# Attention heads of a two-layer decoder trunk in a new order: projection work between heads, values in two groups, activation tables ahead

**Profile.** The page is one execution under the profiler, slowest core; times in us unless marked ns, Lnnn a source line. Parts: engine busy times, 40 slices in busy tenths (PEclk is TensorE's granted clock), DMA queues, the critical chain, the costliest instruction groups (busy, mean ns, idle before and its releaser), DMA issues.

```text
span 1545.8 us, 18788 instructions
## 1 busy us (share of the span) xinstructions
PE 1492.7 (97%) x7076; PEld 1234.0 (80%) x7076; DVE 1202.7 (78%) x1182; ACT 961.6 (62%) x802; POOL 20.7 (1%) x28
## 2 busy tenths in 40 slices
PE   7998999999999999999999999999999999999994
PEld 7867888888858888888878888878888888888883
DVE  3864744446774788898888898889889889889886
ACT  5353544425533477777777777777777777777773
POOL 1000000000000000000000000000000000000000
PEclk9998999999997999999999999999999999999997
DMA  9433455545332289999989999999999999999990
GB/s 349 166 111 100 172 191 171 186 141 184 117 125 71 104 299 376 368 349 376 379 283 367 370 367 357 374 326 340 364 372 352 373 349 333 381 373 343 369 378 33
DMA packets 171346, 430.47 MB, mean 278 GB/s; under 512 B 6720, under 2 KB 23104, under 8 KB 154992
## 3 DMA queue, kind: packets, MB, share of 16 engines
q1 hardware_dynamic: 170256, 423.22, 76.4%
q0 software_dynamic: 992, 5.93, 1.0%
HBM read 428.08 MB, written 1.05 MB: 278 GB/s over the span
## 4 chain that ended last, share of the span: by engine, by line
PE 90%; DVE 5%; ACT 2%; issue 2%; DMA 0%; POOL 0%; DVEq 0%; ACTq 0%; POOLq 0%
PE bank L550 25%; PE bank L552 25%; PE bank L551 25%; PE bank L537 3%; PE bank L774 2%; PE bank L866 1%; PE bank L853 1%; PE bank L584 1%; PE bank L585 1%; PE bank L586 1%; PE bank L510 1%; ACT split L966 1%; DVE work L1584 1%; PE bank L693 1%; DVE x_tok L1210 1%
## 5 line engine op out<-in xcount | busy, mean ns | idle before, releaser
L1219 DVE TENSOR_TENSOR split<-ring,split 128x2048 fp32r<-128x2048 f32 (+1 forms) x397 | 899.2, 2273 | 221.3 <-ACT split L966 220.6
L966 ACT CAST split<-ring 128x2048 fp32r<-128x2048 f32 (+1 forms) x397 | 753.3, 1900 | 236.5 <-PE bank L552 236.3
L550 PE MATMUL bank<-split,xs 128*128 128x512 f32 (+3 forms) x1248 | 485.5, 389 | 9.0 <-DVE split L1219 6.4
L552 PE MATMUL bank<-split,xs 128*128 128x512 f32 (+3 forms) x1248 | 479.0, 384 | 0.0
L551 PE MATMUL bank<-split,xs 128*128 128x512 f32 (+3 forms) x1248 | 478.4, 383 | 0.0
L550 PEld LDWEIGHTS bank<-split,xs 128*128 128x128 f32 x1248 | 236.7, 190 | 52.5 <-DVE split L1219 7.6
L552 PEld LDWEIGHTS bank<-split,xs 128*128 128x128 f32 x1248 | 235.7, 189 | 44.9
L551 PEld LDWEIGHTS bank<-split,xs 128*128 128x128 f32 x1248 | 236.0, 189 | 41.9
L550 PE MATMUL bank<-split,hs 128*128 128x512 f32 x536 | 209.5, 391 | 1.4 <-DVE hs L1473 1.4
L552 PE MATMUL bank<-split,hs 128*128 128x512 f32 x536 | 208.6, 389 | 0.0
L551 PE MATMUL bank<-split,hs 128*128 128x512 f32 x536 | 208.6, 389 | 0.0
(11 more groups left out here) (200 smaller groups left out, 937.0 us busy)
## 6 DMA issues: line engine op xcount, KB each, us to landing
ring<-moe_gate SPq DMA_DIRECT2D x112, 1024.0 KB, 7.2
ring<-moe_up SPq DMA_DIRECT2D x112, 1024.0 KB, 7.3
ring<-moe_down SPq DMA_DIRECT2D x112, 1024.0 KB, 6.8
ring<-w_in SPq DMA_DIRECT2D x16, 1024.0 KB, 8.2
ring<-ffn_gate SPq DMA_DIRECT2D x11, 1024.0 KB, 5.1
ring<-ffn_up SPq DMA_DIRECT2D x11, 1024.0 KB, 5.0
ring<-ffn_down SPq DMA_DIRECT2D x11, 1024.0 KB, 5.1
ring<-w_out SPq DMA_DIRECT2D x8, 1024.0 KB, 4.7
```

What stands on the lines that cost most here:

```text
L550: mm(o, ah, hi[:, kk, cols], start=first and kk == 0, stop=False)
L552: r = mm(o, al, hi[:, kk, cols], start=False, stop=last and kk == k - 1)
L966: copy(run.parts(i)[0], run.raw(i)[:, 0:k * n].rearrange("p (k n) -> p k n", k=k)).then_inc(hi_ok, 1)
L1219: tt(lo, run.raw(i)[:, 0:k * n].rearrange("p (k n) -> p k n", k=k), hi.bitcast(F32), ALU.subtract).then_inc(lo_ok, 1)
```

**Starting point.**

| | us |
|---|---|
| median of 3 executions | 1549.98 (1549.79 to 1552.1) |
| the profiled execution, its own time | 1547.64 |
| its span in the profile | 1545.8 |
| TensorE busy | 1492.7 (97%) |
| VectorE busy | 1202.7 (78%) |
| ScalarE busy | 961.6 (62%) |
| mean granted TensorE clock | 0.981 |

**Computes.**

```python
for l in range(DEPTH):
    proj = x @ w_in[l]
    mq, mk, mv, mo, mi, mf, aq, ak, av, iq, ik, iw = jnp.split(proj, split_at, axis=-1)
    ...
    hm = mlstm_chunkwise(...)
    hm = head_norm(hm, ml_norm_g[l].reshape(ML_HEADS, ML_DIM)).reshape(bsz, s, ML_WIDTH)
    ml_out = (jax.nn.sigmoid(mo.astype(jnp.float32)) * hm).astype(x.dtype)
    ...
    at_out = dsa_attention(aq_r, ak_r, av_h, iq_r, ik_r, iw)
    mix = jnp.concatenate([ml_out, at_out], -1) @ w_out[l]
    x = layer_norm(ALPHA * x + mix, ln1_g[l], ln1_b[l])
    if l % 2 == 0:
        ffn = swiglu(x, ffn_w_gate[j], ffn_w_up[j], ffn_w_down[j])
    else:
        ffn = moe_ffn(x, moe_w_router[j], moe_b_router[j], moe_w_gate[j], moe_w_up[j], moe_w_down[j])
    x = layer_norm(ALPHA * x + ffn, ln2_g[l], ln2_b[l])
```

**Modification.** On TensorE the scores start between the mLSTM numerators, and the gate's projection (`o_half`) is done a token tile at a time between heads. The mLSTM half of `mix` is transposed after heads 1 and 2's values, and tile 0's part of the mLSTM half of the output projection (`ml_filler`, 24 of the 96 matmuls) is put between heads. The values are kept in two groups of four heads in banks 2 and 3, and the first group is scaled and transposed before the values of heads 6 and 7; the output projection now gathers in banks 4 to 7. The one clock-keeping matmul ahead of each head's transposes is gone. On ScalarE and VectorE the splits of `w_out` are moved: 0 and 1 ahead of the heads, 2 between them. VectorE's part of the mLSTM norm is cut in three, with the gating put later. ScalarE loads its activation tables by explicit calls: one set that holds both logarithm and exponential, and one for Silu.

```diff
-        MIX_TR = ((0, 0, 6), (1, 0, 6), (0, 1, 6), (1, 1, 7))
-        ML_BANK, PT_BANK = (6, 7, 0, 1), (3, 7)
+        ML_BANK, PT_BANK = (6, 7, 0, 1), (7, 6)
...
-                        keep_clock((12, 4)[t], (7, 0, 7)[stage - 1])
+                        keep_clock((12, 4)[t], 0)
...
-                for h in range(ML_H):
+                def numerators(h):
...
-                    if h >= 3:
-                        pe.wait_ge(sc_max[l], h - 2)
-                    elif h == 2:
-                        pe.wait_ge(o_ev[l], 1)
...
-                    elif h == 0:
-                        pe.wait_ge(o_ev[l], 2)
-                    keep_clock(1, PT_BANK[h % 2])
+                    elif h == 1:
+                        pe.wait_ge(var_ok[l], 2)
                     pe.wait_ge(sc_exp[l], h + 1)
                     for j in range(3):
                         i = tr(bank[PT_BANK[h % 2]][:, j * P:(j + 1) * P], probs[:, h % 3, j * P:(j + 1) * P], ident)
@@ -709,56 +704,109 @@
                 def values(h):
 
                     if h == 0:
-                        pe.wait_ge(mix_ml[l], 1)
+                        pe.wait_ge(o_ev[l], T)
                     pe.wait_ge(pt_ok[l], h + 1)
                     v = A_V + AT_D * (h // (AT_H // AT_KV))
-                    o = slice(h * AT_D, (h + 1) * AT_D)
+                    g, j = divmod(h, AT_H // 2)
+                    o = [bank[2 + g][:, t * SEQ + j * AT_D:t * SEQ + (j + 1) * AT_D] for t in range(T)]
                     pT = probsT[:, h % 3]
-                    mm(bank[4][:, o], pT[:, 0:P], att[:, 0, v:v + AT_D], start=True, stop=True)
-                    mm(bank[5][:, o], pT[:, P:2 * P], att[:, 0, v:v + AT_D], start=True, stop=False)
-                    mm(bank[5][:, o], pT[:, 2 * P:3 * P], att[:, 1, v:v + AT_D], start=False, stop=True
+                    mm(o[0], pT[:, 0:P], att[:, 0, v:v + AT_D], start=True, stop=True)
+                    mm(o[1], pT[:, P:2 * P], att[:, 0, v:v + AT_D], start=True, stop=False)
+                    mm(o[1], pT[:, 2 * P:3 * P], att[:, 1, v:v + AT_D], start=False, stop=True
                        ).then_inc(pv_mm[l], 1)
 
-                def mix_transposes(g):
-                    t, half, b = MIX_TR[g]
-                    for j in range(4):
-                        k = 4 * half + j
-                        i = tr(bank[b][:, j * P:(j + 1) * P], mix[:, t, k * P:(k + 1) * P], ident)
+                def ml_transposes(t):
+
+                    pe.wait_ge(mix_ml[l], 1)
+                    for k in range(4):
+                        i = tr(bank[4 + t][:, k * P:(k + 1) * P], mix[:, t, k * P:(k + 1) * P], ident)
                     i.then_inc(mtr_mm[l], 1)
 
-                for h in range(AT_H + 4):
-                    if h == 2:
-                        token_halves(l, c0 + N_IN + 2, bank[2:4], vo_mm[l], halves=(1,))
-                    if h < AT_H:
-                        scores(h)
-                    if 2 <= h < AT_H + 2:
-                        prob_transposes(h - 2)
-                    if h >= 4:
-                        values(h - 4)
-                    if h == 5:
-                        mix_transposes(0)
-                    if h == 8:
-                        pe.wait_ge(xs_lo, XS_MIX[l] + 1)
-                        mix_transposes(1)
-
+                def at_transposes(g):
+
+                    pe.wait_ge(mix_at[l], g + 1)
+                    pe.wait_ge(sc_max[l], AT_H - 1 + g)
+                    for k in range(2):
+                        for t in range(T):
+                            c = ML_W + (2 * g + k) * P
+                            i = tr(bank[g][:, k * SEQ + t * P:k * SEQ + (t + 1) * P], mix[:, t, c:c + P], ident)
+                    i.then_inc(mtr_mm[l], 1)
+
+                run = out_run(l)
+
+                def projected(t, q, c):
+
+                    return product(bank[4 + 2 * t + c][:, :], run, q,
+                                   lambda kk: [xs[:, m, 2 * q + kk, t * P:(t + 1) * P] for m in range(2)], 2,
+                                   slice(c * CH, (c + 1) * CH), q == 0, q == 3)
+
+                def ml_filler(c):
+
+                    for q in range(2):
+                        pe.wait_ge(lo_ok, run.count(q + 1))
+                        projected(0, q, c)
+
+                def o_half(t):
+                    token_halves(l, c0 + N_IN + 2, bank[2:4], vo_mm[l], halves=(1,), tiles=(t,))
+
+                numerators(0)
+                numerators(1)
+                scores(0)
+                numerators(2)
+                scores(1)
+                numerators(3)
+                o_half(0)
+                prob_transposes(0)
+                scores(2)
+                o_half(1)
+                prob_transposes(1)
+                scores(3)
+                prob_transposes(2)
+                scores(4)
+                values(0)
+                prob_transposes(3)
+                scores(5)
+                values(1)
+                ml_transposes(0)
+                prob_transposes(4)
+                scores(6)
+                values(2)
+                ml_transposes(1)
+                prob_transposes(5)
+                scores(7)
+                values(3)
+                pe.wait_ge(xs_lo, XS_MIX[l] + 1)
+                ml_filler(0)
+                prob_transposes(6)
+                values(4)
                 pe.wait_ge(xs_lo, XS_MIX[l] + 2)
-                run = out_run(l)
-                for q in range(4):
-                    if q == 2:
-                        pe.wait_ge(xs_lo, XS_MIX[l] + 4)
-                    pe.wait_ge(lo_ok, run.count(q + 1))
-                    for g in range(4):
-                        t, c = divmod(g, 2)
-                        i = product(bank[g][:, :], run, q,
-                                    lambda kk: [xs[:, m, 2 * q + kk, t * P:(t + 1) * P] for m in range(2)], 2,
-                                    slice(c * CH, (c + 1) * CH), q == 0, q == 3)
-                        if q == 3 and g < 3:
-                            i.then_inc(op_mm[l], 1)
+                ml_filler(1)
+                prob_transposes(7)
+                values(5)
+                at_transposes(0)
+                values(6)
+                values(7)
+                for q in range(2):
+                    for c in range(2):
+                        i = projected(1, q, c)
                     i.then_inc(w_read, 1)
-                    if q == 0:
-                        pe.wait_ge(mix_at[l], 1)
-                        mix_transposes(2)
-                        mix_transposes(3)
+                pe.wait_ge(xs_lo, XS_MIX[l] + 3)
+                pe.wait_ge(lo_ok, run.count(3))
+                for c in range(2):
+                    projected(0, 2, c)
+                at_transposes(1)
+                for c in range(2):
+                    i = projected(1, 2, c)
+                i.then_inc(w_read, 1)
+                pe.wait_ge(xs_lo, XS_MIX[l] + 4)
+                pe.wait_ge(lo_ok, run.count(4))
+                for c in range(2):
+                    projected(0, 3, c).then_inc(op_mm[l], 1)
+                for c in range(2):
+                    i = projected(1, 3, c)
+                    if c == 0:
+                        i.then_inc(op_mm[l], 1)
+                i.then_inc(w_read, 1)
                 x_transposes(2 * l + 1)
...
+            def exp_ln_tables():
+                act.preload_act_table_set("natural_log_exp_and_others")
+
+            def silu_tables():
+                act.preload_act_table(ACT.Silu)
...
+                silu_tables()
                 for half in range(2):
+                    split_hi(out_run(l), half)
                     act.wait_ge(conv_y[l], half + 1)
                     fn(qk[:, half * ML_H:(half + 1) * ML_H, :], qk[:, half * ML_H:(half + 1) * ML_H, :], ACT.Silu
                        ).then_inc(conv_ok[l], 1)
+                exp_ln_tables()
                 for t in range(T):
                     act.wait_ge(vo_mm[l], t + 1)
                     copy(v_tok[:, t], bank[t][:, :]).then_inc(v_ev[l], 1)
                 for h in range(ML_H):
                     act.wait_ge(ml_e[l], h + 1)
                     fn(mld[:, h, :], mld[:, h, :], ACT.Exp).then_inc(ml_d[l], 1)
-                split_hi(out_run(l), 0)
+                split_hi(out_run(l), 2)
 
                 def mix_hi(g):
 
-                    t, half, b = MIX_TR[g]
                     act.wait_ge(mtr_mm[l], g + 1)
-                    copy(xs[:, 0, 4 * half:4 * half + 4, t * P:(t + 1) * P],
-                         bank[b][:, :].rearrange("p (k n) -> p k n", k=4)).then_inc(xs_hi, 1)
-
-                for h in range(AT_H):
-                    if h == 2:
-                        rsqrt_start(l, 1, var[:, 0:T * ML_H], rs[:, 0:T * ML_H])
-                        for t in range(T):
-                            act.wait_ge(vo_mm[l], T + t + 1)
-                            fn(og[:, t, :], bank[2 + t][:, :], ACT.Sigmoid).then_inc(o_ev[l], 1)
```

(133 more changed lines are left out.)

**Estimate beforehand.** Engine handoffs were taken to bound the heads, then TensorE alone the output projection. About 10 us gained in each of two layers, less 1 to 2 us for lower clock, made about 19 us: 1531 us, range 1520 to 1543.

**Effect.** New time over old: 1.0033, so close to no change.

| | median us | range us | ratio to before (95% interval) |
|---|---|---|---|
| before | 1549.26 | 1543.92 to 1554.97, and one outlier of 5115.07 | 1 |
| changed | 1554.76 | 1550.47 to 1557.59 | 1.0033 (1.0024 to 1.0043) |

A forecast was written before the change was run, and what follows sets the result against it.

The forecast's parts named there:

- Handoffs between engines bound the heads: Heads of each layer: VectorE busy 22.96 of 32 us, ScalarE 19.03; one split off the chain saves 4 us, two loads 2.6.
- The values of head 7 come 5 to 6 us earlier: End of each layer's heads: values 5 to 6 us earlier although 24 matmuls (5.5 us) were put ahead of them.
- Matmuls at the lower clock cost 1 to 2 us in all: TensorE, both layers: 1 to 2 us taken off the gain in all for matmuls at the lower clock.
- The strongest way to a slower kernel: Clock halves in heads and for 72 projection matmuls (14 us a layer), heads gain half: about 1563 us; slower given 0.05.
- About 2 us of waiting for the last split: Output projection after head 7's values: about 2 us waiting, beside 16.5 us for 72 matmuls and 1 to 2 for transposes.
- The tables save next to nothing in the layer norms: Layer norms: fewer table loads save next to nothing, as VectorE works through there.
- The experts only start earlier: Experts, after the layers: they start earlier, with no other change claimed.

**Why the prediction was wrong.**

The main cause of the measured outcome is TensorE's clock in the attention heads. The changed kernel took the dummy matmuls out of the heads and put a wait of 3.03 us (a table load and two sigmoids on ScalarE) in front of the first values; the granted clock then stood at half, 1.2 GHz, from 110 to 130 us of layer 0 and for another 20 us in the heads of layer 1. With the dummy matmuls put back alone the kernel took 1543.4 us against 1554.8, which is 0.9977 of before: what had been slower was faster. With that wait filled by eight more, the clock held at 2.4 GHz and it took 1537.6 us. The low clock thus costs the changed kernel 17 us (14 by the ratios). The kernel before had the same weakness to a smaller cost: with its own two waits filled it took 1538.5 us, 11 us less than without. The changed order lost 17 where the old one lost 11, and this difference is about the 5 us that was measured.

The second cause is why the new order had nothing to set against this. At an equal clock the two orders take the same time (0.9942 and 0.9937 of before, each to about 0.002). The new one has the last split of `w_out` too late: TensorE waits 2.2 us for it in each layer and then runs seven matmuls at half clock. With that split one place earlier and nothing else, the changed kernel took 1547.3 us instead of 1554.8; with the clock held too, 1531.9 us, 0.9889 of before. So the reordering is worth about 6.6 us (1538.5 to 1531.9) over the old order with its clock held, once its last split is in time. That 1531.9 us is almost the forecast of 1531 is luck: 11 of the 17 to 18 us come from a clock held with dummy matmuls, which the old order gains as well, and the order itself gives 6.6 us where 19 were forecast.

Point by point:

- *Handoffs between engines bound the heads, and taking a split and table loads off their chain makes them shorter.* This failed in the changed kernel as it ran. VectorE and ScalarE were busy for 7 and 8 us less in 98 to 130 us, but TensorE at half clock took their place as the bound: 20 records in 5 us, busy without a break. The chain also got a new piece that the forecast put at nothing: the sigmoids now stood, with their table load, ahead of the first values, which use the banks that they read, and TensorE waited 3.03 us for them.
- *The values of head 7 come 5 to 6 us earlier in spite of 24 more matmuls ahead of them.* This failed. They ended about 4 us later in layer 0 (VectorE's last reciprocal at 136.9 us, from 133.1). With the clock held it stands at 132.6 us: half a microsecond earlier, with the filler and sixteen dummy matmuls in front of it. In the old order with its clock held it stands at 129.9 us. The forecast needed the heads' own work to get about 11 us shorter in each layer (5.5 us of filler taken in and 5 to 6 us gained); at an equal clock it got about 3 us shorter (an estimate: 5.5 less the 2.6 us by which the new order is later). Layer 0 as a whole was 5.9 us shorter than before with the clock held; by my reading that is the half microsecond, the 24 matmuls done early (5.5 us) and 1.9 us that the old projection lost on nine matmuls at half clock, less the 2.2 us of waiting for the last split.
- *Matmuls at the lower clock cost 1 to 2 us in all.* This is the step that failed most: the term measured 17 us in the changed kernel, against 11 in the old one. I had priced only the matmuls of the output projection, and not that all work of the heads on TensorE doubles as well: the scores of one head took 1.58 us and not 0.85, the transposes 0.64 and not 0.33.
- *The strongest way to a slower kernel is that the clock falls without the dummy matmuls and stays at half for the 72 matmuls left.* The right mechanism at the wrong place. Those 72 ran at full clock (0.23 us each) but for seven; the clock had come back at 130 us, with TensorE busy without a break from 115 us on. The heads ran at half. It was given 5 in 100, while the profile had the clock at 0.76 in the heads of layer 1 even with the dummies in place.
- *About 2 us of waiting for the last split.* The size was right, 2.2 us a layer. What the forecast lacked is that the clock can fall after it, which slowed seven matmuls, and that moving the split one place takes the wait away. That move was worth 7.4 us over both layers in the changed kernel, 5.7 with the clock held in the heads.
- *The tables save next to nothing in the layer norms.* Right. In layer 0, from the end of the projection's last matmul to tile 0's normalisation, it took 2.7 us before (157.71 to 160.41) and 2.7 after (157.76 to 160.44), though ScalarE loads no table there any more. By the Trainium skill, "ScalarE: Activation LUTs", section "Table sets: the hidden batching unit", one named set holds both exponential and logarithm; the trace agrees: in the changed kernel the logarithm at 100.61 us is followed by the exponential at 100.94 with no load between them, where before a load of 1.28 us stood.
- *The experts only start earlier.* Nearly: their part took 1.5 us longer in the changed kernel's profile, and about 2.4 us less than before with the dummy matmuls back, with or without the wait filled too. Why is open.

The Trainium skill has the rule behind the main cause, in "TensorE: Matmul & The Clock Gate", section "What's actually happening": "the default state is throttled, and activity releases the throttle." The runs agree: with dummy matmuls in the wait the clock stood at 1.00 through the heads of both layers, and without them at 0.50 for 20 us.

What stays open: why the dummy matmuls are worth 11 us in the new order and nothing in the old one (1548.7 us without them, 0.9996 of before), though the clock there fell 13 us earlier too. Of the 13.5 us between the two profiled spans, layer 0 gave only 0.8 us, layer 1 up to its norm 7.2, the router 1.7 and the experts 3.8. In layer 1 the changed kernel had a stretch of about 7 us at half clock ahead of the heads' long one, and other kernels without the dummy matmuls did not have it. One profile each can't say how often that happens. Open as well is what the table loads are worth alone, as no run puts them back.

**What to carry to other kernels.**

Before work is moved on an engine whose clock depends on what it does, mark every wait of it in the new order, not just the sum of busy times: here filling one wait of about 2.5 us a layer, with matmuls whose result nobody reads, was worth 5.8 us (1543.4 to 1537.6). A dummy matmul is to be judged by what the clock does behind it, and in the order in which it will stand; the same removal cost nothing in one order and 11 us in the other. And when a result has moved, ask first whether it moved at an equal clock: fill the waits in both kernels, and what is left is the worth of the order, with the cost of the dummies in it.

**What the runs showed of the hardware.**

- A wait of TensorE of 2.5 to 3.0 us was followed by half clock in the heads of layer 0 in every profiled kernel that had it (the changed one, the one with the dummy matmuls back, those with the split or the filler moved), and in none where it was filled. In layer 0 of the old order without its dummy matmuls a wait of 2.27 us was followed by half clock too. A wait of 2.16 us ahead of the last 24 matmuls was followed by half clock in both layers of the changed kernel, in neither layer of the one with the dummies back, and only in layer 1 of the one with the wait filled too. So the length of the wait alone does not decide.
- In layer 1 of the changed kernel the clock fell at about 451 us with TensorE busy for all of 445 to 450 us, with matmuls of 1 to 128 columns:

```profile
445.00:450.00 5.00, 5.00 (x43) 4.64 (x41) 3.68 (x8) 0.48 (x3) 0.00 (x0) 1.00 0.37 140
450.00:455.00 5.00, 5.00 (x19) 3.86 (x19) 2.23 (x13) 1.49 (x7) 0.00 (x0) 0.57 0.02 7
```

  The kernel with only its last split moved has the same instructions there and stayed at 1.00. The fall is thus not fixed by the program.
- 25 table loads fewer are 32 us less of ScalarE's time (1.28 us each), and the changed kernel was not faster for them: at an equal clock it took the time of the old order.
